# A hybrid encoder layer on 8 cores: sums stored from the residual's buffer, dummy products in the first gaps, the last root on ScalarE, and a new table of orders

## The chip, the cores and the metric

The kernel runs on the 8 cores of one Trainium2 chip. Each core takes 2,048 of the 16,384 tokens and a halo of 128 on either side; the cores exchange nothing. The metric is the device time of the slowest core in microseconds (us). Engines are named as the profile names them: PE (TensorE), PEld (its weight loads), DVE (VectorE), ACT (ScalarE), POOL (GpSimd), SP (SyncE, which here only issues DMAs; SPq in a trace is its queue).

## The reference

```python
h = rmsnorm(x, pre_norm_g)
q, k, v, g_a, u_p, g_p = split(h @ w_in)           # 512, 128, 128, 512, 512, 512 columns
a = banded_attention(q, k, v, rel_bias, sink) * silu(g_a)   # 8 query heads, 2 KV heads, |i-j| <= 128
p = multiscale_pool(u_p, pool_w, pool_scale) * silu(g_p)    # centred means over 2, 4, 8, 16 tokens, minus the token
x = x + rmsnorm(concat(a, p) @ w_out, post_norm_g)
```

x is 16384 x 1024 in float32. `rmsnorm` divides by the root of the mean square plus 1e-6.

## The kernel before, in words

A core has 18 tiles of x (128 tokens each, number e), 16 query blocks (b) and 4 segments (s) of 512 tokens. The order of all work is one list written out by hand, `ORDER_TEXT`. Every engine's program walks this same list and does its own part of each word ("token"), so the list sets the order on every engine at once, while semaphores set when a part may start. The tokens that matter here:

- `xq.e`, `xr.e`, `xs.e`, `xt.e`: square of x tile e on ACT, its root on POOL, its normalising, its transpose on PE (8 products, L533) and copy on DVE. `cast.j`, `wout.k`: weights turned to bf16 on ACT and POOL. `warm.n.i`: n dummy products on PE (L581).
- `k`, `v`, `q`, `u`, `uh`, `ga`, `gp`: the input projections (L577, `uh`, the pool's halo columns, L587, and the forms at L544 to L565). ACT takes the tanh of a gate (L729) and DVE forms the gate (`gate.*`, L791).
- `qk.b.c`: one of 64 steps: scores of head pair c of block b on PE (L606), biased and with the row's extreme taken on DVE (L815), exponential on ACT (L750). It is then transposed, by PE (`pt.b.c`, L616) or by a DMA that SP issues (`dt.b.c`, L473). The result of the exponential has three buffers, so the exponential of pair n waits for the transpose of pair n-3. `pv.b.c` is the product with V, `on.b`, `ot.b` normalise and transpose the attention output (`ot`, L637).
- `yt.s.g`, `wa.s.g.i`: the pooling. The window sums `wa` run on POOL (L979 to L990), the subtraction `yt` on DVE (L802). `post`, `pp`: its small product and what is made of it.
- `oh.t.h`: half h of tile t's output projection on PE (L664), followed by a Square on ACT (L756) that also sums. `sr.t`: the root of tile t's mean square, two instructions on POOL (L915, L917: add, then power -1/2). `of.t`: DVE scales both halves by the root and by `post_norm_g` and writes them to one of two buffers `os_` (L880, twice 128x512). `rs.t`: POOL adds the residual (L1012, 128x1024). `st.t`: SP stores the sum (L457).

Products other than the scores and the attention output land in a ring of 5 banks of PSUM. Which token gets which bank, and which semaphore says that it is free, is worked out from the list: the bank that is released earliest in the list goes to the next taker. So moving a token can change which engine a product waits for.

Loads of x, of residuals and of late weights go through 6 slots in turn. In the kernel before, the word `st.t` makes SP first wait until POOL has added residual t, then load the next content of that slot, then store tile t:

```python
if tok[0] == "st":
    i = LOAD_NO["rs", tok[1]]
    if i + NSLOT < len(LOADS):
        for name, n in slot_freed(LOADS[i]):
            sp.wait_ge(sig[name], n)
        load(i + NSLOT)
    store(tok[1])
```

`SHARED_RS` names tiles 14 and 15, whose last part is split: for tile 14 POOL adds one half and DVE the other (L837); for tile 15 DVE multiplies both halves by `post_norm_g` (L872) before the root is known, and then scales and adds in one instruction for each half (L832).

Of the kernel before, what the change touches and what calls it, by code (L numbers as in the profile page):

```python
# [75 lines left out]
qk.1.1 pt.0.3 edge wa.0.0.0 pt.1.0 cast.10 u.0.1 cast.11 yt.0.0 wa.0.1.0 cast.12 wa.0.1.1
qk.1.2 pv.0.2 on.0 cast.13 u.0.2 cast.14 u.0.3 pv.0.3 k.2 yt.0.1 wa.0.2.0 wa.0.2.1 wout.0
qk.1.3 cast.15 ga.0.0
qk.2.0 wa.0.2.2 gate.ga.0.0 cast.16 pt.1.1 cast.17 pt.1.2 yt.0.2 wa.0.3.0 wa.0.3.1 ga.0.1
qk.2.1 wout.1 pt.1.3 wa.0.3.2 ga.0.2 ga.0.3 gate.ga.0.1 gate.ga.0.2 gate.ga.0.3 pt.2.0 pv.1.0 gp.0.0 pt.2.1  # L80
qk.2.2 pv.1.1 post.0.0 gate.gp.0.0 wa.0.3.3 gp.0.1
qk.2.3 gate.gp.0.1 v.2 pp.0.0 yt.0.3 pp.0.1 on.1 pv.1.2 u.1.0 post.0.1 pv.1.3 dt.3.0 uc.1
# [1000 lines left out]
```

## Time and profile before

| | |
|---|---|
| median of 3 runs | 277.69 us (277.39 to 277.75) |
| profiled execution, its own time | 277.87 us |
| span of its slowest core (core 4) | 276.8 us |
| spans of the other cores | 273.1 to 276.5 us |
| busy on core 4: PE, DVE, ACT, POOL | 246.4 (89%), 185.0 (67%), 178.9 (65%), 146.8 (53%) us |
| PE's share of the chain that ended last | 75% |
| DMA traffic of the core | 52.63 MB |
| dummy products | 32, in four groups of 8 |

The busy time of an engine says what it worked, not whether anything waited for it; the chain that ended last says which work the end hung on. All times of a trace count from the start of the core's span.

### The profile page before, as it was taken

The numbers are of one execution on the slowest core, as the hardware profiler recorded it, in microseconds if no ns is written. First come the engines' busy times: TensorE is split into PE (matmuls) and PEld (weight loads), VectorE is DVE, ScalarE is ACT, GpSimd is POOL, SyncE is SP. The second block draws the span as 40 slices with busy tenths as digits, with TensorE's granted clock in tenths as the row PEclk, the third lists the DMA queues.
The fourth block names the chain that finished last, engine by engine and source line by source line (L and its number), as shares of the span: only waits on it lengthen the run. The fifth ranks groups of instructions, "written<-read, shape, count | busy, mean of one in ns | idle before, by whom it ended". The sixth has DMA issues, their size and how long they took to land.

```text
span 276.8 us, 7440 instructions; the slowest of 8 cores (273.1 to 276.8 us)
## 1 busy us (share of the span) xinstructions
PE 246.4 (89%) x1973; PEld 144.1 (52%) x2002; DVE 185.0 (67%) x453; ACT 178.9 (65%) x459; POOL 146.8 (53%) x201
## 2 busy tenths in 40 slices
...
GB/s 146 310 282 326 273 240 321 315 114 283 260 288 29 261 129 199 188 145 208 280 71 137 203 208 144 129 209 108 254 60 70 28 202 247 198 211 147 76 140 165
DMA packets 55271, 52.63 MB, mean 190 GB/s; under 512 B 40448, under 2 KB 43168, under 8 KB 55232
## 3 DMA queue, kind: packets, MB, share of 16 engines
...
q14 instruction: 21, 0.17, 0.3%
...
## 4 chain that ended last, share of the span: by engine, by line
PE 75%; DMA 7%; issue 5%; SPq 4%; DVE 3%; POOL 2%; ACT 2%; DVEq 0%; POOLq 0%; ACTq 0%
PE ring L577 36%; PE ring L664 17%; PE sS L606 8%; DMA sb_slots<-x_ext 6%; PE ob L629 4%; SPq L420 2%; PE ring L533 2%; PE ring L544 2%; PE ring L553 2%; PE ring L616 2%; SPq L429 2%; PE ring L637 1%; POOL sb_os L1012 1%; DMA y<-sb_os 1%; PE ring L647 1%
## 5 line engine op out<-in xcount | busy, mean ns | idle before, releaser
L577 PE MATMUL ring<-sb_hT,sb_Win_b 128*128 128x512 bf16 (+4 forms) x597 | 112.4, 336 | 1.2 <-DVE sb_nm L815 0.6
L750 ACT ACTIVATE sb_P<-sb_sc,sb_nm 128x385 bf16<-128x385 f32 x128 | 77.9, 610 | 39.0 <-DVE sb_nm L815 32.8
L815 DVE CUSTOM_DVE_ANT_0 sb_sc<-sS,sb_B 128x385 f32<-128x385 f32 x128 | 66.3, 554 | 23.8 <-PE sS L606 18.4
L577 PEld LDWEIGHTS ring<-sb_hT,sb_Win_b 128*128 128x128 bf16 x608 | 54.1, 98 | 46.8 <-issue 2.8
L664 PE MATMUL ring<-sb_Wout_b,sb_G 128*128 128x512 bf16 x243 | 57.6, 379 | 2.2 <-DVE sb_nm L815 0.7
L1012 POOL TENSOR_TENSOR sb_os<-sb_os,sb_slots 128x1024 f32<-128x1024 f32 (+1 forms) x15 | 34.2, 2285 | 9.7 <-DVE sb_os L880 9.7
L664 PEld LDWEIGHTS ring<-sb_Wout_b,sb_G 128*128 128x128 bf16 x256 | 24.0, 98 | 27.3 <-issue 2.5
L606 PE MATMUL sS<-sb_kz,sb_qT 128*128 128x384 bf16 x128 | 32.8, 333 | 1.0 <-DVE sb_nm L815 0.9
L915 POOL TENSOR_SCALAR sb_r<-sb_ms 128x1 f32<-128x1 f32 x16 | 4.8, 299 | 50.3 <-ACT sb_junk L756 49.9
L979 POOL TENSOR_TENSOR sb_ta<-sb_upT 128x527 f32<-128x527 f32 x16 | 17.0, 1063 | 19.1 <-ACT sb_upT L737 10.3
L756 ACT ACTIVATE sb_junk<-ring 128x512 bf16<-128x512 f32 x32 | 18.8, 588 | 12.1 <-PE ring L664 10.8
L880 DVE SCALAR_TENSOR_TENSOR sb_os<-ring,sb_rstd,sb_gpost 128x512 f32<-128x512 f32 x30 | 21.1, 745 | 7.3 <-POOL sb_rstd L917 5.5
L729 ACT ACTIVATE sb_tt<-ring 128x512 f32<-128x512 f32 x32 | 18.7, 587 | 9.5 <-PE ring L577 5.9
L685 ACT ACTIVATE sb_junk<-sb_slots 128x1024 bf16<-128x1024 f32 x18 | 19.0, 1056 | 8.9 <-DMA sb_slots<-x_ext 8.5
L750 ACT ACTIVATION_READ_ACCUMULATOR sb_P<-sb_sc,sb_nm 128x1 f32 x128 | 23.9, 187 | 0.0
L791 DVE SCALAR_TENSOR_TENSOR sb_G<-sb_tt,ring 128x512 bf16<-128x512 f32 x32 | 21.4, 680 | 2.7 <-ACT sb_tt L729 2.7
L629 PEld LDWEIGHTS ob<-sb_v,sb_PT 128*128 128x128 bf16 x384 | 17.2, 98 | 6.8 <-issue 0.7
L774 DVE TENSOR_SCALAR sb_xb<-sb_slots,sb_rstd 128x1024 bf16<-128x1024 f32 x10 | 7.6, 762 | 19.0 <-POOL sb_rstd L911 18.0
L848 DVE TENSOR_TENSOR sb_onorm<-ob,sb_rden 128x512 bf16<-128x512 f32 x16 | 11.1, 692 | 12.5 <-PE ob L629 6.7
L629 PE MATMUL ob<-sb_v,sb_PT 128*128 128x64 bf16 x384 | 19.2, 193 | 0.1
L533 PE MATMUL ring<-sb_ident,sb_xb 128*128 128x128 bf16 x144 | 12.3, 234 | 5.3 <-DVE sb_xb L774 5.3
L781 DVE COPY sb_hT<-ring 128x1024 bf16<-128x1024 bf16 x18 | 12.3, 686 | 6.5 <-PE ring L533 6.5
...
## 6 DMA issues: line engine op xcount, KB each, us to landing
...
```

What stands on the lines that cost most here:

```text
L577: m = pe.matmul(bank(tok)[:, off:off + m_], lhsT=Win_b[:, dk, wcol:wcol + 128], rhs=hT[:, dk, col:col + m_], start=(dk == 0), stop=(dk == 7))
L606: m = pe.matmul(sS[:, g, 1 - g:385 - g], lhsT=qT[s % 2][:, c, (b % 4) * 128:(b % 4 + 1) * 128], rhs=kz[:, g, b * 128:b * 128 + 384], start ...
L629: m = pe.matmul(ob[:, h * 64:(h + 1) * 64], lhsT=PT[:, (n - 1) % NPT, 3 * g + j, :], rhs=v[:, (b + j) % RING_V, 64 * g:64 * g + 64], start ...
L664: m = pe.matmul(bank(tok), lhsT=lhs, rhs=Wout_b[:, ek, half * 512:(half + 1) * 512], start=(ek == 4), stop=(ek == 3))
L685: act.activation(out=junk[:], in_=slot(("xs", e)), func=AF.Square, scale=1.0 / 32.0, accum_out=ms[:, e:e + 1]).then_inc(sig["act_sq"], 1)
L729: act.activation(out=tt[:, (n - 1) % 2, :], in_=bank(tok), func=AF.Tanh, scale=0.5).then_inc(sig["act_tanh"], 1)
L750: act.activation(out=P[:, (n - 1) % 3, 31 + 385 * g:416 + 385 * g], in_=sc[:, g, :], func=AF.Exp, bias=nm[:, g:g + 1], scale=-1.0, accum_o ...
L756: act.activation(out=junk[:, 0:512], in_=bank(tok), func=AF.Square, scale=1.0 / 32.0, accum_out=ms2[:, t, half:half + 1]).then_inc(sig["ac ...
L791: dve.scalar_tensor_tensor(out=G[s % 2][:, c + (4 if which == "gp" else 0), :], in0=tt[:, (n - 1) % 2, :], scalar=1.0, in1=bank(tok[1:]), ...
L815: dve.tensor_tensor_reduce(out=sc[:, g, :], in0=sS[:, g, 0:385], in1=B[:, 4 * g + c, ::-1], scale=-1.0, scalar=3e38, op0=ALU.add, op1=ALU. ...
L880: dve.scalar_tensor_tensor(out=os_[:, t % 2, cols], in0=bank(("oh", t, half)), scalar=rstd2[:, t:t + 1], in1=gpost[:, cols], op0=ALU.mult, ...
L1012: pool.tensor_tensor(out=os_[:, t % 2, 0:n], in0=os_[:, t % 2, 0:n], in1=slot(tok)[:, 0:n], op=ALU.add).then_inc(sig["pool_res"], 1)
```

## The change

Four things change.

1. The sum with the residual is written into the residual's own slot and stored from there. The reload of the slot therefore has to wait until the store has landed (semaphores `os0`, `os1`), and becomes a token of its own, `ld.t`. In return DVE's `of.t` no longer waits for the store of tile t-2, only for POOL's add of it.
2. 40 dummy products more (`warm`: 72 instead of 32), all new ones between the first x tiles and the first score step.
3. The root of tile 15 leaves POOL. ACT computes it: one Sqrt on a small tile right behind the last exponential, whose result is not used, and the real one behind the last Square; DVE adds 1e-6 ahead of it and takes the reciprocal behind it. Tile 14's residual is now added by POOL alone, in two halves.
4. `ORDER_TEXT` is set anew from one end to the other.

```diff
         def store(t):
+            src = slot(("rs", t))
+            if t < 14:
+                sp.wait_ge(sig["pool_res"], t + 1)
+                sp.dma_start(out=y_d[t * 128:(t + 1) * 128, :], in_=src).then_inc(sig[f"os{t % 2}"], 16)
+                return
...
             if tok[0] == "st":
-                i = LOAD_NO["rs", tok[1]]
-                if i + NSLOT < len(LOADS):
-                    for name, n in slot_freed(LOADS[i]):
-                        sp.wait_ge(sig[name], n)
-                    load(i + NSLOT)
                 store(tok[1])
+            elif tok[0] == "ld":
+                t = tok[1]
+                sp.wait_ge(sig[f"os{t % 2}"], 16 * (t // 2 + 1))
+                load(LOAD_NO["rs", t] + NSLOT)
...
+                if tok == ("qk", 15, 3):
+                    act.activation(out=std15[:], in_=rstd[:, 0:1], func=AF.Sqrt).then_inc(sig["act_root"], 1)
...
+                if tok == ("oh", 15, 1):
+                    act.wait_ge(sig["act_sqo"], 32)
+                    act.wait_ge(sig["dve_s15"], 1)
+                    act.wait_ge(sig["act_root"], 1)
+                    act.activation(out=std15[:], in_=ms2[:, 15, 1:2], func=AF.Sqrt, bias=s15[:], scale=1.0).then_inc(sig["act_root"], 1)
...
-            elif kind == "rs" and tok[1] in SHARED_RS:
+            elif kind == "rs" and tok[1] == 15:
...
+                dve.wait_ge(sig["act_root"], 2)
+                dve.reciprocal(out=rstd2[:, t:t + 1], in_=std15[:]).then_inc(sig["dve_root"], 1)
...
+                        if half == 0:
+                            dve.tensor_scalar(out=s15[:], in0=ms2[:, t, 0:1], scalar1=EPS, scalar2=None, op0=ALU.add).then_inc(sig["dve_s15"], 1)
...
                 if t >= 2:
-                    dve.wait_ge(sig[f"os{t % 2}"], 16 * (t // 2))
+                    dve.wait_ge(sig["pool_res"], t - 1)
...
-            elif kind == "sr":
+            elif kind == "sr" and tok[1] < 15:
...
-                pool.tensor_tensor(out=os_[:, t % 2, 0:n], in0=os_[:, t % 2, 0:n], in1=slot(tok)[:, 0:n], op=ALU.add).then_inc(sig["pool_res"], 1)
+                if t == 14:
+                    for half in range(2):
...
+                pool.tensor_tensor(out=slot(tok), in0=os_[:, t % 2, :], in1=slot(tok), op=ALU.add).then_inc(sig["pool_res"], 1)
```

What the table does to an engine is seen at three places. The first is PE between the projection of q for block 0 (128x512 x32) and the first scores (128x384). L533 transposes a tile of x, L544 and L553 are v and k of segment 1, L581 (L579 after the change) the dummy products. Before:

```order
L565 MATMUL ring<-sb_hT,sb_Win_b 128x512 x32
L533 MATMUL ring<-sb_ident,sb_xb 128x128 x16
L544 MATMUL ring<-sb_hT,sb_Win_b 128x256 x8
L533 MATMUL ring<-sb_ident,sb_xb 128x128 x8
L553 MATMUL ring<-sb_Win_b,sb_hT 128x128 x16
L533 MATMUL ring<-sb_ident,sb_xb 128x128 x8
L606 MATMUL sS<-sb_kz,sb_qT 128x384
```

After:

```order
L563 MATMUL ring<-sb_hT,sb_Win_b 128x512 x32
L531 MATMUL ring<-sb_ident,sb_xb 128x128 x8
L579 MATMUL ob<-sb_ident 128x128 x8
L531 MATMUL ring<-sb_ident,sb_xb 128x128 x8
L542 MATMUL ring<-sb_hT,sb_Win_b 128x256 x8
L579 MATMUL ob<-sb_ident 128x128 x20
L551 MATMUL ring<-sb_Win_b,sb_hT 128x128 x16
L579 MATMUL ob<-sb_ident 128x128 x12
L531 MATMUL ring<-sb_ident,sb_xb 128x128 x16
L604 MATMUL sS<-sb_kz,sb_qT 128x384
```

The 40 new dummy products stand in three groups between tile 5's transpose and tile 7's, and the last two transposes come together, right ahead of the scores.

The second place is SP's queue from block 5 to block 8. L473 (L472) is the transposing DMA, L457 (L445) the store of a tile, L429 (L427) and L437 (L435) loads into a slot. Before:

```order
L473 DMA_TRANSPOSE sb_PT<-sb_P 128x6x128 [waits act_exp,pe_group] x4
L437 DMA sb_slots<-x_ext 128x1024 [waits pool_xb]
L429 DMA sb_slots<-x_ext 128x1024 [waits pool_res]
L457 DMA y<-sb_os 128x1024 [waits pool_res]
L473 DMA_TRANSPOSE sb_PT<-sb_P 128x6x128 [waits act_exp,pe_group]
L429 DMA sb_slots<-x_ext 128x1024 [waits pool_res]
L457 DMA y<-sb_os 128x1024 [waits pool_res]
L473 DMA_TRANSPOSE sb_PT<-sb_P 128x6x128 [waits act_exp,pe_group] x6
L429 DMA sb_slots<-x_ext 128x1024 [waits pool_res]
L457 DMA y<-sb_os 128x1024 [waits pool_res]
```

After:

```order
L427 DMA sb_slots<-x_ext 128x1024 [waits pool_xb]
L445 DMA y<-sb_slots 128x1024 [waits pool_res]
L472 DMA_TRANSPOSE sb_PT<-sb_P 128x6x128 [waits act_exp,pe_group]
L435 DMA sb_slots<-x_ext 128x1024 [waits os0]
L472 DMA_TRANSPOSE sb_PT<-sb_P 128x6x128 [waits act_exp,pe_group] x2
L445 DMA y<-sb_slots 128x1024 [waits pool_res]
L472 DMA_TRANSPOSE sb_PT<-sb_P 128x6x128 [waits act_exp,pe_group] x5
L427 DMA sb_slots<-x_ext 128x1024 [waits os1]
L472 DMA_TRANSPOSE sb_PT<-sb_P 128x6x128 [waits act_exp,pe_group] x3
L445 DMA y<-sb_slots 128x1024 [waits pool_res]
L427 DMA sb_slots<-x_ext 128x1024 [waits os0]
L445 DMA y<-sb_slots 128x1024 [waits pool_res]
```

The first store now stands one transpose ahead of its reload, and the reload (`waits os0`) stands ahead of the transposes of pairs 5.2 and 5.3. The store of tile 2 and its reload stand directly behind each other, ahead of the transposes of block 8.

The third place is ACT's end: L750 (L748) is an exponential, L756 a Square of `oh`. Before:

```order
L750 ACTIVATE sb_P,sb_den<-sb_sc,sb_nm 128x385 x2
L756 ACTIVATE sb_junk,sb_ms<-ring 128x512
L750 ACTIVATE sb_P,sb_den<-sb_sc,sb_nm 128x385 x2
L756 ACTIVATE sb_junk,sb_ms<-ring 128x512
L750 ACTIVATE sb_P,sb_den<-sb_sc,sb_nm 128x385 x2
L756 ACTIVATE sb_junk,sb_ms<-ring 128x512 x5
```

After:

```order
L748 ACTIVATE sb_P,sb_den<-sb_sc,sb_nm 128x385 x2
L756 ACTIVATE sb_junk,sb_ms<-ring 128x512
L748 ACTIVATE sb_P,sb_den<-sb_sc,sb_nm 128x385 x2
L751 ACTIVATE sb_std<-sb_rstd 128x1
L756 ACTIVATE sb_junk,sb_ms<-ring 128x512 x5
L763 ACTIVATE sb_std<-sb_ms,sb_s 128x1
```

The first Sqrt (L751) stands between the last exponential and the Square of tile 13's second half; the second (L763) is ACT's last instruction.

## Rows read from the trace of the kernel before

**Rows 1.** Cores of the profiled execution: span and mean granted clock.

```profile
core 0: 276.5 us, clock 0.996
...
core 4: 276.8 us, clock 0.984
```

**Rows 2.** Windows of core 4: busy of PE, PEld, DVE, ACT, POOL; granted clock; DMA.

```profile
28.00:34.00 6.00, 3.60 (x23) 1.67 (x22) 1.78 (x3) 4.34 (x9) 1.84 (x5) 1.00 1.01 281
34.00:40.00 6.00, 3.11 (x40) 2.49 (x41) 2.77 (x5) 3.30 (x8) 2.42 (x6) 0.95 1.02 222
40.00:42.00 2.00, 1.87 (x12) 1.24 (x12) 1.22 (x3) 0.95 (x1) 0.00 (x0) 0.50 1.08 282
42.00:44.00 2.00, 1.54 (x4) 0.73 (x6) 1.33 (x5) 1.51 (x6) 0.79 (x2) 0.50 1.05 271
44.00:46.00 2.00, 2.00 (x7) 0.82 (x6) 0.22 (x1) 0.25 (x1) 0.56 (x1) 0.50 1.06 381
```

**Rows 3.** Timeline of core 4, PE: a group of dummy products (start, us, ...).

```profile
16.02 0.61 PE L581 MATMUL ob<-sb_ident 128*128 128x128 bf16 x8
```

**Rows 4.** Instructions of line 587 (`uh`) on core 0, and what PE waited for.

```profile
L587 PE MATMUL ring<-sb_hT,sb_Win_b x32: 168/170/171, 53.1 to 53.9; 128*128 128x16 bf16 x32
...
  ACT sb_Win_b L700: 1.0, 1
```

**Rows 5.** Timeline of core 4, PE: start, us, operation, idle before and releaser.

```profile
170.47 0.81 PE L664 MATMUL ring<-sb_Wout_b,sb_G 128*128 128x512 bf16 x3 [0.57 <-DVE sb_G L791]
...
197.68 1.67 PE L664 MATMUL ring<-sb_Wout_b,sb_G 128*128 128x512 bf16 x7 [0.69 <-DVE sb_nm L815]
...
221.16 0.38 PE L637 MATMUL ring<-sb_ident,sb_onorm 128*128 128x128 bf16 x4 [1.34 <-DVE sb_G L791]
```

**Rows 6.** Timeline of core 4, DVE and POOL: pooling subtractions, and a residual add.

```profile
161.03 0.68 DVE L802 SCALAR_TENSOR_TENSOR sb_yT<-sb_ta,sb_upT 128x512 bf16<-128x512 f32 x1
...
204.82 2.75 DVE L802 SCALAR_TENSOR_TENSOR sb_yT<-sb_ta,sb_upT 128x512 bf16<-128x512 f32 x1 [0.17 <-POOL sb_ta L979]
...
204.67 2.35 POOL L1012 TENSOR_TENSOR sb_os<-sb_os,sb_slots 128x1024 f32<-128x1024 f32 x1
```

**Rows 7.** Timeline of core 4, SP's queue: transposes of pairs 5.2 and 8.0.

```profile
126.32 1.92 SPq L473 DMA_TRANSPOSE sb_PT<-sb_P  x1
...
161.69 1.21 SPq L473 DMA_TRANSPOSE sb_PT<-sb_P  x1
```

**Rows 8.** Issue to landing: stores (line 457), then transposes (line 473).

```profile
DMA to landing us min/median/max: 2.6/5.8/8.5
...
DMA to landing us min/median/max: 2.7/3.5/8.6
```

**Rows 9.** Timeline of core 4, ACT: exponential 6.1, and the tanh behind 8.3.

```profile
135.02 0.62 ACT L750 ACTIVATE sb_P<-sb_sc,sb_nm 128x385 bf16<-128x385 f32 x1 [1.96 <-DMA sb_PT<-sb_P]
...
170.42 0.60 ACT L729 ACTIVATE sb_tt<-ring 128x512 f32<-128x512 f32 x1 [2.11 <-DVE sb_G L791]
```

**Rows 10.** Timeline of core 4, ACT, start of the kernel: its load of tables.

```profile
4.00 1.28 ACT L677 ACT_TABLE_LOAD   x1 [4.00 <-issue]
```

**Rows 11.** Timeline of core 4, the end, by start.

```profile
260.99 0.19 ACT L750 ACTIVATION_READ_ACCUMULATOR sb_P<-sb_sc,sb_nm 128x1 f32 x1
261.43 0.60 ACT L756 ACTIVATE sb_junk<-ring 128x512 bf16<-128x512 f32 x1 [0.25 <-PE ring L664]
...
263.27 4.67 POOL L1012 TENSOR_TENSOR sb_os<-sb_os,sb_slots 128x1024 f32<-128x1024 f32 x2
263.40 1.41 DVE L880 SCALAR_TENSOR_TENSOR sb_os<-ring,sb_rstd,sb_gpost 128x512 f32<-128x512 f32 x2 [1.55 <-POOL sb_rstd L917]
...
269.16 1.41 DVE L880 SCALAR_TENSOR_TENSOR sb_os<-ring,sb_rstd,sb_gpost 128x512 f32<-128x512 f32 x2 [0.90 <-POOL sb_rstd L917]
...
271.92 1.04 POOL L917 TENSOR_TENSOR sb_rstd<-sb_r,sb_nhalf 128x1 f32<-128x1 f32 x1
...
273.13 1.41 DVE L832 SCALAR_TENSOR_TENSOR sb_os<-ring,sb_rstd,sb_slots 128x512 f32<-128x512 f32 x2 [0.59 <-POOL sb_rstd L917]
```

More of the change, by code:

```diff
@@ L76 @@
[L76 to L82, printed above, removed]
@@ new lines @@
+qk.0.0 xr.9 q.0.3 q.1.0
+qk.0.1 q.1.1 xs.9 pt.0.0
+qk.0.2 q.1.2 cast.6 pt.0.1 cast.7 xt.9 pv.0.0 pt.0.2 cast.8 cast.9
+qk.0.3 q.1.3 pv.0.1
+qk.1.0 uh edge u.0.0
+qk.1.1 pt.0.3 wa.0.0.0 cast.10 cast.11 cast.12 yt.0.0 u.0.1 pt.1.0 wa.0.1.0 wa.0.1.1 on.0 cast.13 pv.0.2
+qk.1.2 yt.0.1 wa.0.2.0 wa.0.2.1 pv.0.3 wa.0.2.2 u.0.2 u.0.3 k.2
+qk.1.3 ga.0.0
+qk.2.0 cast.14 ga.0.1 cast.15 wout.0 gate.ga.0.0 cast.16 pt.1.1 cast.17 wout.1
+qk.2.1 pt.1.2 yt.0.2 ga.0.2 wa.0.3.0 pt.1.3 ga.0.3 pt.2.0 gp.0.0 gate.ga.0.1 gate.ga.0.2 pv.1.0 pv.1.1
@@ new lines @@
+qk.4.0 dt.3.3 ga.1.3 gp.1.0 xr.11 gate.ga.1.1 gate.ga.1.2 ot.2 wout.6 gate.ga.1.3
+qk.4.1 wout.7 gate.gp.1.0 wa.1.3.0 wa.1.3.1 xs.11 oh.0.0 xt.10 pv.3.2 pv.3.3 pp.1.0 on.3 oh.0.1 wa.1.3.2 xr.12
+qk.4.2 gp.1.1 sr.0 dt.4.0 wa.1.3.3
+qk.4.3 oh.1.0 oh.1.1 xs.12 of.0 sr.1 gate.gp.1.1 ot.3 xq.13 xr.13 pv.4.0
+qk.5.0 of.1 gp.1.2 xt.11 xt.12
+qk.5.1 dt.4.1 dt.4.2 rs.0 gp.1.3 oh.2.0 yt.1.3
+qk.5.2 dt.4.3 post.1.1 pp.1.1 dt.5.0 oh.2.1 uc.2 gate.gp.1.2 gate.gp.1.3 xs.13 pv.4.1
+qk.5.3 q.2.0 on.4 pv.4.2
+qk.6.0 st.0 pv.4.3 q.2.1 q.2.2
@@ new lines @@
+qk.8.0 dt.8.2 xs.14 ga.2.1
+qk.8.1 gate.ga.2.0 wa.2.2.2 wa.2.3.0 v.3 wa.2.3.1 dt.8.3 oh.5.0
+qk.8.2 ga.2.2
+qk.8.3 yt.2.3 ga.2.3 wa.2.3.2 rs.4 pv.7.3 wa.2.3.3 gate.ga.2.1 oh.5.1 on.7 xq.16 gate.ga.2.2 gate.ga.2.3 oh.6.0 xt.14
+qk.9.0 st.4 of.5 gate.gp.2.0 gp.2.0 gp.2.1 xt.15
+qk.9.1 xr.15 xr.16 gp.2.2 ld.3 ld.4 sr.5 dt.9.0 xt.16 dt.9.1
+qk.9.2 pv.8.0 xq.17 gate.gp.2.1 dt.9.2 xs.15 gp.2.3 ot.7 pv.8.1 pp.2.0 pv.8.2 xs.16 xr.17 dt.9.3
+qk.9.3 post.2.0 on.8 dt.10.0 pv.8.3 gate.gp.2.2 q.3.0 gate.gp.2.3 uc.3 oh.6.1
@@ L254, in slot_freed @@
         return [("pool_wout", NTH[tok])]
-    return [("pool_res", NTH[tok])]
+    raise KeyError(tok)
 HT_DONE = {}
@@ L500, in sp_program @@
         sp.wait_ge(sig["os1"], 16 * 8)
-        for t in SHARED_RS:
+        for t in (14, 15):
             sp.wait_ge(sig[f"oh{t % 2}"], 16)
```

151 lines of the change are left out of this document (61 added, 90 removed).

## The prediction

> **What bounds the kernel now.** I read the page first, then cores, windows, and PE's timeline with its idle times, and last the chain's end. PE is busy 89% of the span and makes up 75% of the chain that ended last, so between about 50 and 257 us a gain has to come out of PE's own idle time or its clock; work taken off another engine is worth nothing there by itself. Three stretches are different.
>
> The opening: PE has work for only 3.60 of the 6 us from 28 and 3.11 of the next 6, since it waits for x and its normalising. Behind that gap core 4 goes from granted clock 1.00 to 0.50, that is from 2.4 to 1.2 GHz, for the three windows from 40 to 46, with 1.87 + 1.54 + 2.00 = 5.41 us busy at half speed [rows 2]. The reader should see that the cores don't agree: core 0 ran at a mean clock of 0.996 and core 4 at 0.984, and yet they end 0.3 us apart [rows 1]. Core 0 lost no clock; it lost 1.0 us in front of `uh`, where PE waited for a cast of weights [rows 4]. A delay of the opening reaches the end whole, since PE has hardly a gap behind it that could swallow it.
>
> The middle: PE's timeline has few stalls. The three above half a us that the new order can touch are those at 170.5 (0.57), 197.7 (0.69) and 221.2 (1.34) [rows 5].
>
> The end, from about 257: PE runs out of work and the chain goes through the tiles' roots on POOL, the scaling on DVE, the add on POOL and the store [rows 11].
>
> **The change, part by part.**
>
> *Dummy products.* A group of 8 took 0.61 us [rows 3], 0.076 each, so 40 cost at most 3.05 us of PE. The idle time of the 12 us from 28 is 2.40 + 2.89 = 5.29 us [rows 2], and the new groups stand inside it, around segment 1's k and v. I cost them at nothing; what hides them is PE's wait for x tiles 6 to 8. If that cover is gone on a core whose x comes early, some of the 3.05 us is on the path. What they can save is half of the 5.41 us that ran at half speed, 2.7 us, on core 4. The slowest core is what counts, though. Core 0 lost no clock, and it ends at 276.5, so the end moves by 0.3 from the clock alone. The rest depends on core 0's wait of 1.0 for the cast [rows 4], whose order against the other words is new too; nothing of before shows how much of it goes, so I take half, 0.5. Opening: **-0.8**, between -0.3 (core 0 unchanged) and -2.7 (every core gains what core 4 can).
>
> *PE's stalls in the middle.* At 170.5 the projection of tile 6 waits for its bank, which the gate ga.2.1 on DVE frees. That gate was late because a pooling subtraction ahead of it ran at the same time as POOL's residual add and took some four times as long: such a subtraction takes 0.68 alone and took 2.75 beside an add of 2.35 at 204.8 [rows 6]. In the new list the subtraction yt.2.2 stands well ahead of the add of tile 4, so the two no longer meet. At 197.7 tile 7's second half waited for a bank that block k.4's copies on ACT freed, and these stand behind an exponential; k.4 now comes later and the product takes another bank. At 221.2 the transpose of block 11 waited for gate ga.3.0; now that gate and the next stand ahead of step 12.1, and the transpose follows a bank that the copy of block 10 frees. All three go by the list: 0.57 + 0.69 + 1.34 = **-2.6**, between 0 (each stall comes back at another place) and -2.6.
>
> *Store from the slot.* On DVE the wait of `of.t` for a store falls away; it ended no wait on the path in the rows that I took, so I cost it at nothing. On SP a wait is added: the reload stands behind the store's landing, 2.6 to 8.5 us after issue, 5.8 in the middle [rows 8], and behind the waiting reload stand the transposing DMAs of the coming pairs. The exponential of pair n waits for the transpose of pair n-3, and the products of PE stand behind the exponentials, so this queue is short of slack where the exponentials already waited for it: exponential 6.1 waited 1.96 us for a transpose that SP had issued at 126.3 [rows 7, 9]. There, a load and store 0 (each half a MB) now stand ahead of transpose 5.1, and reload 0 with its wait ahead of 5.2. Store 0 is issued some 3 us ahead of reload 0, which leaves up to 2.8 of the median 5.8 as wait. I take **+1.0**, between 0 (the store lands in 2.6) and +2.8. The second such place is store 2 and reload 2, one directly behind the other ahead of transpose 8.0. That transpose was issued at 161.7. Store 2 can go out when exponential 7.3 is done and transposed, at about 158, lands at about 164, and 8.0 would be issued 2.5 to 4.7 us later than before. ACT has 2.11 us of slack a little behind exponential 8.3 [rows 9], where it waits for DVE anyway, so 4.7 - 2.1 = 2.6 is the worst; I take **0**, as PE keeps a list of other products ready there. The other reloads stand where SP has no transpose that anything is waiting for.
>
> *The end.* ACT ends its last exponential at 260.99 + 0.19 = 261.18, and the Square of tile 13's second half begins at 261.43, having waited 0.25 for PE [rows 11]. The new Sqrt stands between them and needs its table: the load took 1.28 us at the kernel's start [rows 10], and a small instruction on ACT takes about 0.19. So the Square begins at 261.18 + 1.28 + 0.2 = 262.66, late by 1.23. What is late next: the root of tile 13 on POOL (1.23 later), then POOL's two adds, which began directly behind that root at 263.27 and took 4.67, so they end at 264.50 + 4.67 = 269.17 instead of 267.94; then tile 14's root, and DVE's scaling of tile 14, which began 1.22 after the adds' end (269.16) and so begins at 270.39 and ends at 271.80. Behind it DVE multiplies tile 15's two halves (a pair like the 1.41 of these rows) to 273.2, takes the reciprocal (0.2), and scales and adds, 1.41, to 274.8; with gaps 275.0. Before, this ended at 273.13 + 1.41 = 274.54. In return the end loses DVE's add for tile 14 and POOL's root of 1.04 at 271.92, which DVE had waited 0.59 us for. Sum **+0.5**. If the load delayed nothing, the same chain would end 1.23 + 0.2 earlier, that is at 273.6, -0.95. If the scaling of tile 15 has to wait for POOL's second half of tile 14, it is +1.5.
>
> Here the Trainium skill speaks against the change. "ScalarE: Activation LUTs", section "What ACT_TABLE_LOAD costs", puts a switch of tables at 1283 ns of load and about 1380 ns of drain. The row has 1.28 and agrees with the first number; no row here shows a drain, as ACT had nothing ahead of it at the kernel's start. By the page's whole price the end would be an estimated +1.9 instead of +0.5, and the forecast 277.2.
>
> *Sum.* -0.8 - 2.6 + 1.0 + 0 + 0.5 = -1.9. Against the profiled execution's own time of 277.87 that is 276.0; that execution lay 0.18 above the median of 277.69, so against the median it is **275.8 us**.
>
> **The rivals.**
>
> *SP's queue blocks (slower).* Reload 0 costs its +2.8 and reload 2 its +2.6, since SP does nothing else while it waits, and stores with loads in flight land late. For it: an exponential of before already waited 1.96 us for a transpose, and a store's landing of 8.5 exists [rows 8, 9]. Against it: the median is 5.8, and behind store 0 the list has a step of work. Sum -0.8 - 2.6 + 5.4 + 0.5 = +2.5: **280.2 us**. It decides from the point at which the two reloads together cost more than 1.0 + 1.9 = 2.9 us.
>
> *The end gains in full.* The last products of PE leave room for the table, or tile 13 is not the chain; the end gives -0.95. Sum -4.35 + 1.0 = -3.35, with the clock as above: **274.3 us**. For it: DVE waited for POOL's root 0.59 and 0.90 us [rows 11], and this goes. Against it: the working above, where the load stands exactly ahead of a Square with 0.25 of slack.
>
> *Nothing to measure.* The stalls that go come back as others, since PE's next wait is for the same exponentials, and core 0 keeps its late cast, so that of the sum only the opening's -0.3 is left: **277.4 us**. For it: the kernel's stalls add up to 1% of the span only, and a table set anew has 64 steps in which to make others.
>
> *The table costs twice.* ACT was idle ahead of its first load [rows 10]; between an exponential and a Square it must run empty and fill again. If that costs as much as the load once more, 1.28 us on the same chain, the forecast becomes 275.8 + 1.3 = **277.1 us**, just at the edge of what can be told from before. The page named above gives just this rule, and the trace agrees with its load alone.
>
> **How the numbers follow.** Forecast 0.36, end in full 0.20, nothing to measure 0.14, table twice 0.08, SP's queue 0.22. A change of 0.2%, 0.55 us, is about what a measurement of this kernel can tell from none. The table's case lies on that bound and counts half on either side. Faster by more than 0.2% is 0.36 + 0.20 + 0.04 = 0.60, within it 0.14 + 0.04 = 0.18, slower 0.22. The range takes in all but the outer part of SP's queue and of the opening's -2.7: 273.4 to 279.0.
>
> **What would show it.** In the changed profile: granted clock 1.00 in all windows from 28 to 48 on every core (the dummies do their work), or 0.50 in some (they don't); `uh` earlier than 53.1 on core 0. No stall above 0.5 us on PE at the first half of tile 6, second half of tile 7 and at the transpose of block 11; a stall elsewhere in the middle is the step "goes by the list" failing. On SP, the time between store 0's issue and reload 0's, and of store 2 and reload 2; exponentials 6.1 and 8.3 with their waits for a transpose, and PE's stalls behind them. At the end, the table load between the last exponential and tile 13's second Square, and the distance of that Square from the last store. The forecast is wrong if the reloads block more than one transpose that an exponential waits for, if the new list makes a stall of a microsecond or more of its own, or if the load of the table hides.

## The result, and the profile after

The changed kernel took 274.54 us (median of 4 runs, 274.22 to 275.40) against 277.72 for the kernel before beside it: ratio 0.9895, 95% interval 0.9871 to 0.9918, 3.2 us less. Forecast were 275.8 and 1.9 less. The profiled execution took 274.84. In some executions of any kernel here the cores of one die show a lower clock and the time is 15 us or more longer; every median and ratio below leaves those out.

Its cores, as in [rows 1]:

```profile
core 0: 273.6 us, clock 0.988
...
core 2: 273.7 us, clock 0.994
...
core 4: 270.4 us, clock 0.996
```

Core 4, slowest before, is 6.4 us shorter, and the slowest is now core 2, which had ended at 274.1. The metric takes the maximum of eight cores, so one core's gain says little. To compare kernels I cut every core's span at two places: the first halo product (line 587, 585 in the changed kernel) and the start of the last exponential pair (step 15.3). Means over the eight cores, in us, before and after: opening 52.6 and 52.0, middle 205.5 and 202.5, end 17.0 and 17.5. So the middle gave 3.0, the opening 0.6, and the end took 0.5.

**Opening.** The windows of core 4, in the order of [rows 2]:

```profile
34.00:40.00 6.00, 4.82 (x75) 4.44 (x73) 2.86 (x5) 2.38 (x5) 0.81 (x3) 1.00 1.05 234
40.00:42.00 2.00, 1.49 (x10) 0.61 (x7) 1.49 (x5) 1.92 (x6) 0.79 (x2) 1.00 1.05 284
42.00:44.00 2.00, 2.00 (x13) 0.99 (x11) 0.96 (x3) 1.68 (x5) 0.40 (x1) 1.00 1.05 386
```

and of core 0:

```profile
42.00:44.00 2.00, 2.00 (x6) 0.73 (x5) 0.21 (x2) 1.62 (x5) 0.00 (x0) 0.50 1.04 373
44.00:46.00 2.00, 2.00 (x9) 0.90 (x8) 0.62 (x3) 0.60 (x1) 0.70 (x1) 0.69 1.04 326
```

The new products fill the stretch from 34 to 40 (busy 4.82 instead of 3.11), and core 4 keeps 2.4 GHz. Core 0 still falls to 1.2 GHz, as does core 3; before, six of eight cores fell. Core 0's halo products, as in [rows 4], now wait for no cast, and yet start at 53.5 instead of 53.1: what the wait gave, the clock took.

```profile
L585 PE MATMUL ring<-sb_hT,sb_Win_b x32: 169/169/172, 53.5 to 54.3; 128*128 128x16 bf16 x32
```

**Middle.** [rows 5] had three stalls of PE. Two more idle times stood at 208 in the same trace:

```profile
208.20 0.32 PE L606 MATMUL sS<-sb_kz,sb_qT 128*128 128x384 bf16 x1 [0.79 <-DVE sb_nm L815]
208.68 0.32 PE L606 MATMUL sS<-sb_kz,sb_qT 128*128 128x384 bf16 x1 [0.16 <-DVE sb_nm L815]
```

In the changed kernel, core 4 from 160 to 218 us, one idle time is left:

```profile
216.76 1.44 PE L551 MATMUL ring<-sb_Win_b,sb_hT 128*128 128x128 bf16 x23 [0.35 <-DVE sb_G L856]
```

The pooling subtraction that had met an add, as in [rows 6] (DVE, then POOL, whose 5.13 are two adds in a row). It starts 1.91 us into the pair, so it meets only the end of the first add:

```profile
199.75 1.00 DVE L807 SCALAR_TENSOR_TENSOR sb_yT<-sb_ta,sb_upT 128x512 bf16<-128x512 f32 x1
...
197.84 5.13 POOL L1020 TENSOR_TENSOR sb_slots<-sb_os,sb_slots 128x1024 f32<-128x1024 f32 x2
```

SP's queue on core 2, around store 0 and its reload, as in [rows 7], and the exponentials 6.0 and 6.1 there, as in [rows 9]:

```profile
122.64 0.38 SPq L445 DMA_DIRECT2D y<-sb_slots  x1
123.17 1.93 SPq L472 DMA_TRANSPOSE sb_PT<-sb_P  x1
129.52 0.33 SPq L435 DMA_DIRECT2D sb_slots<-x_ext  x1
130.01 1.22 SPq L472 DMA_TRANSPOSE sb_PT<-sb_P  x1
...
130.27 0.62 ACT L748 ACTIVATE sb_P<-sb_sc,sb_nm 128x385 bf16<-128x385 f32 x1 [3.03 <-DMA sb_PT<-sb_P]
135.20 0.62 ACT L748 ACTIVATE sb_P<-sb_sc,sb_nm 128x385 bf16<-128x385 f32 x1 [2.66 <-DMA sb_PT<-sb_P]
```

Reload 0 stands 6.9 us behind store 0 (4.8 to 7.1 on the eight cores), and transpose 5.2 behind it. Of the two exponentials that wait, only 6.1 needs transpose 5.2. 6.0 needs transpose 5.1, which SP issued at 123.17, ahead of the reload; its wait of 3.03 is that transpose landing late, not SP's wait. Core 2's middle is 203.9, the shortest is core 7's with 201.4.

The second place of the forecast, store 2 and reload 2 ahead of transpose 8.0, on core 5, with exponential 8.3, which needs that transpose (rows: store 2, reload 2, store 3, transpose 8.0, exponential 8.3, and PE behind it):

```profile
155.54 0.51 SPq L445 DMA_DIRECT2D y<-sb_slots  x1
160.65 0.33 SPq L427 DMA_DIRECT2D sb_slots<-x_ext  x1
161.07 0.38 SPq L445 DMA_DIRECT2D y<-sb_slots  x1
161.61 1.97 SPq L472 DMA_TRANSPOSE sb_PT<-sb_P  x1
...
167.84 0.62 ACT L748 ACTIVATE sb_P<-sb_sc,sb_nm 128x385 bf16<-128x385 f32 x1 [3.55 <-DMA sb_PT<-sb_P]
...
170.57 3.65 PE L575 MATMUL ring<-sb_hT,sb_Win_b 128*128 128x384 bf16 x32 [0.55 <-DVE sb_G L796]
175.32 0.61 PE L531 MATMUL ring<-sb_ident,sb_xb 128*128 128x128 bf16 x8 [1.10 <-DVE sb_os L883]
```

Reload 2 stands 5.1 us behind store 2. Six of the eight cores wait at exponential 8.3. From exponential 8.2 to 10.0 the other seven cores take 22.2 us, with waits of up to 1.64 at 8.3; core 5, with 3.55, takes 24.1. So a wait at 8.3 costs what exceeds about 1.7.

**End**, core 2, as in [rows 10, 11]:

```profile
257.26 0.19 ACT L748 ACTIVATION_READ_ACCUMULATOR sb_P<-sb_sc,sb_nm 128x1 f32 x1
257.47 1.28 ACT L751 ACT_TABLE_LOAD   x1
258.76 0.20 ACT L751 ACTIVATE sb_std<-sb_rstd 128x1 f32<-128x1 f32 x1
258.87 0.58 ACT L756 ACTIVATE sb_junk<-ring 128x512 bf16<-128x512 f32 x1
...
260.69 4.67 POOL L1020 TENSOR_TENSOR sb_slots<-sb_os,sb_slots 128x1024 f32<-128x1024 f32 x2
...
266.56 1.41 DVE L883 SCALAR_TENSOR_TENSOR sb_os<-ring,sb_rstd,sb_gpost 128x512 f32<-128x512 f32 x2 [0.89 <-POOL sb_rstd L920]
...
269.61 1.41 DVE L837 SCALAR_TENSOR_TENSOR sb_slots<-ring,sb_rstd,sb_slots 128x512 f32<-128x512 f32 x2 [0.17 <-DVE sb_rstd L832]
```

Counted from the start of step 15.3's exponentials (256.14 here, 259.87 before), tile 13's Square begins 2.73 us behind it instead of 1.56, POOL's adds 4.55 instead of 3.40, tile 14's scaling 10.42 instead of 9.29, the last scaling 13.47 instead of 13.26. A delay of 1.15 runs down the chain, and the two instructions fewer on POOL and DVE give back 0.9. To the end of the last scaling it is 14.67 us before and 14.88 after as a mean, within 0.02 on each core: 0.21 more. The rest of the 0.5 lies behind it, in the last stores: from the last scaling to the end of the span it is 2.1 to 2.9 us before and 2.4 to 3.3 after.

### The profile page after: what moved, and what is told of

Its sections match the earlier page's. It is cut to its first block, busy times and chain, and to the rows that moved or that the text cites. A ratio compares the mean times of both kernels' runs of the same rounds, so it can differ in the third digit from the quotient of the medians.

```text
span 273.7 us, 7552 instructions; the slowest of 8 cores (269.1 to 273.7 us)
## 1 busy us (share of the span) xinstructions
PE 249.6 (91%) x2042; PEld 146.6 (54%) x2042; DVE 179.8 (66%) x454; ACT 180.1 (66%) x462; POOL 147.8 (54%) x200
## 4 chain that ended last, share of the span: by engine, by line
PE 75%; DMA 9%; issue 5%; DVE 4%; ACT 2%; POOL 2%; ACTq 0%; SPq 0%; DVEq 0%; POOLq 0%
PE ring L575 32%; PE ring L662 15%; PE sS L604 6%; PE ob L627 4%; DMA sb_PT<-sb_P 3%; DMA sb_upT<-onehot 3%; PE ring L542 3%; PE ring L551 3%; PE ring L563 3%; DMA y<-sb_slots 2%; PE ring L531 2%; PE ring L614 2%; PE ob L579 1%; PE ring L635 1%; PE ring L645 1%
## 5 line engine op out<-in xcount | busy, mean ns | idle before, releaser
L748 ACT ACTIVATE sb_P<-sb_sc,sb_nm 128x385 bf16<-128x385 f32 x128 | 78.0, 611 | 44.0 <-DVE sb_nm L820 26.4
L662 PE MATMUL ring<-sb_Wout_b,sb_G 128*128 128x512 bf16 x256 | 60.0, 379 | 0.1
L1020 POOL TENSOR_TENSOR sb_slots<-sb_os,sb_slots 128x1024 f32<-128x1024 f32 x14 | 33.3, 2392 | 2.7 <-DVE sb_os L883 2.7
L918 POOL TENSOR_SCALAR sb_r<-sb_ms 128x1 f32<-128x1 f32 x15 | 4.5, 302 | 50.7 <-ACT sb_junk L756 50.4
L604 PE MATMUL sS<-sb_kz,sb_qT 128*128 128x384 bf16 x128 | 31.8, 327 | 0.0
L756 ACT ACTIVATE sb_junk<-ring 128x512 bf16<-128x512 f32 x32 | 18.8, 589 | 11.4 <-PE ring L662 10.8
L748 ACT ACTIVATION_READ_ACCUMULATOR sb_P<-sb_sc,sb_nm 128x1 f32 x128 | 24.1, 188 | 0.0
L982 POOL TENSOR_TENSOR sb_ta<-sb_upT 128x527 f32<-128x527 f32 x16 | 17.5, 1096 | 11.7 <-ACT sb_upT L735 10.3
L912 POOL TENSOR_SCALAR sb_r<-sb_ms 128x1 f32<-128x1 f32 x18 | 4.5, 250 | 33.1 <-ACT sb_junk L683 32.7
L779 DVE TENSOR_SCALAR sb_xb<-sb_slots,sb_rstd 128x1024 bf16<-128x1024 f32 x10 | 7.8, 784 | 17.5 <-POOL sb_rstd L914 11.9
L627 PEld LDWEIGHTS ob<-sb_v,sb_PT 128*128 128x128 bf16 x384 | 16.3, 98 | 5.4 <-issue 0.5
L627 PE MATMUL ob<-sb_v,sb_PT 128*128 128x64 bf16 x384 | 18.2, 193 | 0.3 <-DVE sb_onorm L849 0.3
## 6 DMA issues: line engine op xcount, KB each, us to landing
sb_G<-w_in SPq DMA_DIRECT2D x4, 512.0 KB, 13.2
```

What stands on the lines that cost most here:

```text
L604: m = pe.matmul(sS[:, g, 1 - g:385 - g], lhsT=qT[s % 2][:, c, (b % 4) * 128:(b % 4 + 1) * 128], rhs=kz[:, g, b * 128:b * 128 + 384], start ...
L627: m = pe.matmul(ob[:, h * 64:(h + 1) * 64], lhsT=PT[:, (n - 1) % NPT, 3 * g + j, :], rhs=v[:, (b + j) % RING_V, 64 * g:64 * g + 64], start ...
L662: m = pe.matmul(bank(tok), lhsT=lhs, rhs=Wout_b[:, ek, half * 512:(half + 1) * 512], start=(ek == 4), stop=(ek == 3))
L748: act.activation(out=P[:, (n - 1) % 3, 31 + 385 * g:416 + 385 * g], in_=sc[:, g, :], func=AF.Exp, bias=nm[:, g:g + 1], scale=-1.0, accum_o ...
L756: act.activation(out=junk[:, 0:512], in_=bank(tok), func=AF.Square, scale=1.0 / 32.0, accum_out=ms2[:, t, half:half + 1]).then_inc(sig["ac ...
L1020: pool.tensor_tensor(out=slot(tok), in0=os_[:, t % 2, :], in1=slot(tok), op=ALU.add).then_inc(sig["pool_res"], 1)
```

## The experiments

Ratios are to the kernel before, run beside each; the last three columns are means over eight cores of one profiled execution, in us. These means carry a spread of their own: the changed kernel, x3, x4, y3 and z1 have the same opening word for word, and it lies between 51.4 and 52.9; the middle is the same in the changed kernel, x2, x3, x4 and y4, and lies between 201.8 and 203.1.

| kernel | ratio (95% interval) | opening | middle | end |
|---|---|---|---|---|
| before | 1 | 52.6 | 205.5 | 17.0 |
| changed, first time | 0.9895 (0.9871 to 0.9918) | 52.0 | 202.5 | 17.5 |
| x1 changed, again | 0.9885 (0.9860 to 0.9910) | 52.0 | 202.2 | 17.7 |
| x2 without the 40 dummies | 0.9906 (0.9888 to 0.9924) | 53.1 | 201.8 | 17.5 |
| x3 end as before | 0.9854 (0.9834 to 0.9874) | 51.4 | 203.1 | 16.7 |
| x4 table load later | 0.9851 (0.9834 to 0.9867) | 51.9 | 202.7 | 16.4 |
| y1 before, three words moved | 0.9926 (0.9901 to 0.9950) | 53.0 | 203.4 | 17.0 |
| y2 before, with 40 dummies | 0.9969 (0.9944 to 0.9995) | 52.1 | 205.0 | 16.8 |
| y3 changed, stored from os_ | 1.0179 (1.0159 to 1.0200) | 52.9 | 209.6 | 17.5 |
| y4 changed, 16 dummies more | 0.9869 (0.9853 to 0.9885) | 52.0 | 202.0 | 17.5 |
| z1 changed, two reloads later | 0.9877 (0.9857 to 0.9897) | 51.7 | 202.0 | 17.6 |
| z2 x4, y4 and z1 together | 0.9802 (0.9776 to 0.9829) | 51.9 | 201.6 | 16.3 |
| z3 changed code, old table | 1.0069 (1.0049 to 1.0089) | 52.1 | 206.1 | 17.4 |

**x1**, the changed kernel again, is the one that x2 to x4 stand beside: 275.06 us.

> The changed kernel as it is, timed beside the three next ones so that they can be compared on one chip. All theories expect it where it was, 274.5 within 0.5, that is 3.2 us below the kernel before.

**x2**

```diff
-... xt.5 warm.8.4 xq.7 ... xq.9 warm.8.5 warm.12.6 xs.8 v.1 warm.12.7 xt.7 xt.8
+... xt.5 xq.7 ... xq.9 xs.8 v.1 xt.7 xt.8
```

> The changed kernel without the 40 new dummy products, all else the same. Theory A (the gain sits in PE's stalls between 50 and 257 us, the dummies bring little on the slowest core): 0.3 to 1.2 us above the changed kernel, with a granted clock near 0.50 between 40 and 46 us on five or six cores instead of two; halo product to the end of the span stays near 219 to 221.5 us on each core. Rival B (the gain is the clock that the dummies keep): 2 us or more above the changed kernel, most of the 3.2 us gone.

Measured: 275.39, 0.3 above x1 by the medians and 0.6 by the ratios, with intervals that overlap; the opening is 1.1 longer as a mean, and all eight cores fell to 0.50 to 0.54. Core 5:

```profile
40.00:42.00 2.00, 0.96 (x9) 0.99 (x10) 1.35 (x2) 1.32 (x3) 0.04 (x1) 0.53 1.03 268
42.00:44.00 2.00, 1.81 (x8) 0.63 (x6) 1.66 (x5) 0.78 (x3) 0.75 (x2) 0.50 1.05 333
44.00:46.00 2.00, 2.00 (x6) 0.65 (x5) 0.00 (x0) 1.21 (x5) 0.69 (x1) 0.50 1.05 385
```

So the dummies do their work and are not the gain: without them some 2.6 of the 3.2 us are still there by the ratio.

**x3**: ScalarE's two Sqrts, DVE's sum and reciprocal go; `sr.15` is POOL's again, one word earlier in the table, and tile 14's second half DVE's.

```diff
-                if tok == ("qk", 15, 3):
-                    act.activation(out=std15[:], in_=rstd[:, 0:1], func=AF.Sqrt).then_inc(sig["act_root"], 1)
...
-            elif kind == "sr" and tok[1] < 15:
+            elif kind == "sr":
```

> The changed kernel with the end as before: the last root on POOL, no Sqrt on ScalarE, and tile 14's second half added by VectorE. Theory A (the table load delays tile 13's second Square by 1.23 us, and this outweighs what the end saves): 0.3 to 0.7 us below the changed kernel, from the last exponential to the end 0.5 us shorter on each core. Rival C (the root on ScalarE is worth its load): above the changed kernel by 0.5 or more.

Measured: 273.96, 1.1 below x1 by the medians and 0.9 by the ratios, with intervals that overlap; the end is 0.7 to 1.0 shorter. More than expected, in the direction of theory A: this part of the change made the kernel slower. That its middle is 0.9 longer than x1's is no part of the edit. It sits at reload 2: exponential 8.3 waits 3.54 to 4.77 us for transpose 8.0 on cores 5 to 7, and exponential 8.2 to 10.0 takes 24.0 to 25.3 us there instead of 22.2.

**x4**

```diff
-                if tok == ("qk", 15, 3):
+                if tok == ("oh", 13, 1):
                     act.activation(out=std15[:], in_=rstd[:, 0:1], func=AF.Sqrt).then_inc(sig["act_root"], 1)
```

> The changed kernel with the unused Sqrt, and with it the table load, moved from behind the last exponential to behind the Square of tile 13's second half, where ScalarE then waits for PE. Theory A: the load is hidden, that Square begins some 1.3 us earlier, POOL's adds and tile 14's scaling follow, and the time falls by 1.0 to 1.4 us, to about 273.3. Rival D (the end hangs on PE's products and not on tile 13's root, or the switch costs as much again beyond its row): less than 0.4 us.

Measured: 273.74, 1.3 below x1 by the medians and 0.9 by the ratios. To the end of the last scaling it is 13.73 us on every core, 1.15 less than in the changed kernel. ScalarE on core 4:

```profile
255.16 0.60 ACT L754 ACTIVATE sb_junk<-ring 128x512 bf16<-128x512 f32 x1 [0.26 <-PE ring L662]
255.66 0.19 ACT L754 ACTIVATION_READ_ACCUMULATOR sb_junk<-ring 128x1 f32 x1
255.87 1.28 ACT L758 ACT_TABLE_LOAD   x1
...
257.16 0.20 ACT L758 ACTIVATE sb_std<-sb_rstd 128x1 f32<-128x1 f32 x1
...
257.75 0.60 ACT L754 ACTIVATE sb_junk<-ring 128x512 bf16<-128x512 f32 x1 [0.39 <-PE ring L662]
```

The same load costs nothing here: the Square behind it waits another 0.39 for PE. Rival D falls.

**y1**

```diff
-... pv.7.2 yt.2.2 wa.2.3.0 / ... gp.2.0 rs.4 on.7 ...
+... pv.7.2 yt.2.2 rs.4 wa.2.3.0 / ... gp.2.0 on.7 ...
-... k.4 rs.7 post.2.3 / qk.11.1 yt.3.0 wa.3.1.0
+... k.4 post.2.3 / qk.11.1 yt.3.0 rs.7 wa.3.1.0
-qk.12.0 sr.8 u.3.3 yt.3.2 / ... pv.11.1 gate.ga.3.0 pv.11.2
+qk.12.0 sr.8 u.3.3 gate.ga.3.0 yt.3.2 / ... pv.11.1 pv.11.2
```

> The kernel before with three words of its table moved and nothing else; PE's own order is the same to the last product. The add of tile 4 goes ahead of the pooling windows wa.2.3.0, the add of tile 7 behind the subtraction yt.3.0, the gate ga.3.0 ahead of the subtraction yt.3.2. Theory A (PE's stalls came from VectorE being late, in two cases since its subtraction ran beside POOL's add): the stalls of 0.57 at 170.5, 0.79 + 0.16 at 208.2 and 1.34 at 221.2 go, the two subtractions of 2.52 and 2.75 us take 0.7, and the time falls by 2.4 to 2.9 us. Rival E (stalls only move, since PE is fed by the exponentials): less than 1 us, with new stalls of the same sum behind the old places.

Measured: 275.98, 1.8 below by the medians and 2.1 by the ratio, the middle 2.1 shorter; short of the 2.4 expected. The subtraction ahead of the stall at 170.5, with POOL's add, as it was before, on core 4:

```profile
167.20 2.52 DVE L802 SCALAR_TENSOR_TENSOR sb_yT<-sb_tb,sb_upT 128x512 bf16<-128x512 f32 x1
...
166.82 2.35 POOL L1012 TENSOR_TENSOR sb_os<-sb_os,sb_slots 128x1024 f32<-128x1024 f32 x1
```

The two subtractions of core 4 in y1:

```profile
167.08 0.69 DVE L802 SCALAR_TENSOR_TENSOR sb_yT<-sb_tb,sb_upT 128x512 bf16<-128x512 f32 x1
203.98 0.69 DVE L802 SCALAR_TENSOR_TENSOR sb_yT<-sb_ta,sb_upT 128x512 bf16<-128x512 f32 x1 [0.17 <-POOL sb_ta L979]
```

and all that is left of PE's idle time from 160 to 222:

```profile
196.61 1.89 PE L664 MATMUL ring<-sb_Wout_b,sb_G 128*128 128x512 bf16 x8 [0.48 <-ACT sb_kz L706]
218.55 0.38 PE L637 MATMUL ring<-sb_ident,sb_onorm 128*128 128x128 bf16 x4 [0.89 <-DVE sb_onorm L848]
```

The stalls at 170.5 and 208.2 are gone whole, since subtraction and add no longer meet. The one at 221 fell from 1.34 to 0.89: with the gate in time, the transpose next waits for DVE's normalising of block 11. Moving one word cured a cause there, not the stall. Rival E holds in part for that one and falls for the others. The stall at 197.7, which none of the three words touches, is still there, with 0.48.

**y2**: in the kernel before.

```diff
-... q.0.0 xt.5 xq.7 ... xt.6 k.1 xq.8 / xr.8 xs.8 bias xt.7 v.1 xq.9 xr.9 xt.8
+... q.0.0 xt.5 warm.8.4 xq.7 ... xt.6 k.1 xq.8 warm.8.5 warm.12.6 / xr.8 xs.8 bias xt.7 v.1 xq.9 xr.9 warm.12.7 xt.8
```

> The kernel before with the 40 dummy products at the places where the changed kernel has them, and nothing else. Theory A: the clock is kept on most cores, the halo product begins 0.3 to 1.2 us earlier as a mean over the cores, and the slowest core gains 0.2 to 1.0 us. Rival B (the dummies are the gain): 2 us or more.

Measured: 277.05, 0.7 below by the medians and 0.9 by the ratio of 0.9969; three cores instead of six with a low clock, opening 0.5 shorter. As theory A has it.

**y3**

```diff
-            src = slot(("rs", t))
+            src = os_[:, t % 2, :]
...
-                sp.wait_ge(sig[f"os{t % 2}"], 16 * (t // 2 + 1))
+                sp.wait_ge(sig["pool_res"], t + 1)
                 load(LOAD_NO["rs", t] + NSLOT)
...
-                    dve.wait_ge(sig["pool_res"], t - 1)
+                    dve.wait_ge(sig[f"os{t % 2}"], 16 * (t // 2))
```

> The changed kernel with sums written to and stored from the two output buffers as before; the reloads, still words of their own, wait only for POOL's add, and VectorE's scaling waits for the store of tile t-2 again. Theory A (storing from the slot costs SP its waits for landing, in the forecast 1.0 us at blocks 5 and 6, and brings nothing on VectorE): 0 to 1.0 us below the changed kernel, with transposes 5.2 and 8.0 issued earlier. Rival F (VectorE's wait for the store was worth something, and its removal is part of the gain): above the changed kernel, with stalls of PE behind VectorE's scaling.

Measured: 282.88, 5.1 above the kernel before and some 8 above the changed one. Theory A was wrong by far here. DVE, SP and PE of core 4:

```profile
160.51 1.41 DVE L884 SCALAR_TENSOR_TENSOR sb_os<-ring,sb_rstd,sb_gpost 128x512 f32<-128x512 f32 x2 [7.76 <-DMA y<-sb_os]
...
155.17 0.52 SPq L445 DMA_DIRECT2D y<-sb_os  x1
...
163.48 0.96 PE L604 MATMUL sS<-sb_kz,sb_qT 128*128 128x384 bf16 x2 [6.23 <-DVE sb_nm L820]
```

The new table puts store 2 behind transpose 7.3, and DVE's scaling of tile 4, which needs that store's buffer, directly behind it, into step 7.3. DVE waits 7.76 us with the scores of the next steps behind it, and SP, whose transposes need their exponentials, cannot be quicker. In the changed kernel the same scaling starts at 152.15 without a wait.

**y4**

```diff
-... v.1 warm.12.7 xt.7 xt.8
+... v.1 warm.12.7 xt.7 warm.16.8 xt.8
```

> The changed kernel with 16 dummy products more, between the last two transposes ahead of the first scores, where PE still waits 1.18 us for x. Theory A (in the changed kernel the slowest cores are those that still fall to a granted clock of 0.50 from 42 us): the clock stays at 1.00 on all cores, the halo product begins no later anywhere, and the slowest core gains 0.3 to 1.5 us. Rival G (the slowest core is one whose x or weights come late): within 0.4 us of the changed kernel, or slower if the products delay the scores.

Measured: 274.12 and a ratio 0.0016 below x1's, inside either interval. All eight cores stay at 1.00, and the opening's mean is what it was, 52.0. No gain from the clock can be told here, neither in that mean nor in the time, as rival G has it.

**z1**

```diff
-... dt.5.1 ld.0 sr.2 ... dt.5.2 pv.5.1 / qk.6.2 dt.5.3 xq.14
+... dt.5.1 sr.2 ... dt.5.2 pv.5.1 / qk.6.2 dt.5.3 ld.0 xq.14
-... pv.6.2 ld.2 k.3 ... yt.2.2 dt.8.1 wa.2.2.1
+... pv.6.2 k.3 ... yt.2.2 dt.8.1 ld.2 wa.2.2.1
```

> The changed kernel with two words moved: the reload of slot 0 behind transpose 5.3 instead of ahead of 5.2, the reload of slot 2 behind transpose 8.1 instead of ahead of 8.0. Theory A (SP's wait for a store's landing delays transposes that exponentials wait for): transposes 5.2 and 8.0 are issued 2 to 6 us earlier, halo product to last exponential falls to 201.4 to 202 us on every core from a mean of 202.3, and the slowest core gains 0.3 to 1.5 us. Rival H (what differs between the cores there comes from the load on the DMA engines and not from SP's wait): within 0.3 us of the changed kernel.

Measured: 274.31, ratio 0.9877. The queue does what it should; core 2, where the three transposes 5.1 to 5.3 now come in one run and the reload behind them:

```profile
123.46 6.73 SPq L472 DMA_TRANSPOSE sb_PT<-sb_P  x3
130.29 0.53 SPq L435 DMA_DIRECT2D sb_slots<-x_ext  x1
```

The middle's mean, 202.0, lies inside the spread of the same middle without the edit, and against x1 the time can't be told apart. The two places tell more than the mean.

At reload 0 the edit gave nothing. Exponential 6.1 waits for no transpose on any core, but 6.0 still does, for transpose 5.1, which stood ahead of the reload all along: 3.56 us on core 2, 1.84 on core 0, the two cores at 202.5. From the halo products to exponential 7.0 it is 91.3 us as a mean, in x1 as in z1.

At reload 2 the wait is gone, here on core 5 (stores 2 and 3, transposes 8.0 and 8.1, exponential 8.3):

```profile
155.75 0.98 SPq L445 DMA_DIRECT2D y<-sb_slots  x2
158.43 3.08 SPq L472 DMA_TRANSPOSE sb_PT<-sb_P  x2
...
164.78 0.62 ACT L748 ACTIVATE sb_P<-sb_sc,sb_nm 128x385 bf16<-128x385 f32 x1 [0.28 <-DVE sb_nm L820]
```

No core of z1 or z2 waits for transpose 8.0, and exponential 8.2 to 10.0 takes 22.2 us on all sixteen. With reload 2 ahead of that transpose (the changed kernel, x1 to x4, y4), 17 of 48 cores take 22.3 to 25.3; the means of the six executions are 0.1 to 1.0 above 22.2. So theory A's mechanism holds for reload 2 and falls for reload 0. Why transpose 5.1 lands late on some cores is open; rival H was not tested by itself.

**z2**: the edits of x4, y4 and z1 in one kernel.

> The changed kernel with the unused Sqrt behind tile 13's second Square, 16 dummy products more ahead of the last transpose of the opening, and the two reloads moved as in the kernel beside it. If the three pieces add up: about 1.1 from the end, 0.3 to 1 from the opening and 0.3 to 1 from the reloads, that is 272.5 to 273.0. If they share the same slowest core: about 273.5.

Measured: 271.93, ratio 0.9802: 5.5 us below the kernel before by the ratio, and at the ratios' quotient with x1 (0.992) 2.3 below the changed one. That is below the 272.5 expected at best, though inside what the three pieces add up to (1.7 to 3.1). The end is 16.3 and seven of the eight middles are 201.4 to 201.6, the eighth 202.1.

**z3**: the changed code with the old table, and `ld.t` put ahead of `st.(t+1)`, for t from 0 to 9.

```diff
-qk.5.3 pv.4.3 rs.1 on.4 st.0 q.2.0 rs.2 / ... sr.3 st.1 xq.14
+qk.5.3 pv.4.3 rs.1 on.4 st.0 q.2.0 rs.2 / ... sr.3 ld.0 st.1 xq.14
```

> The changed kernel with the table of the kernel before: sums stored from the slot and the last root on ScalarE, but the old order and 32 dummy products; each reload stands directly ahead of the next store. Theory A (the table is the gain, the rest costs): 0.5 to 1.5 us above the kernel before, the end 0.5 us longer and the middle where it was or up to 1 us longer through SP's waits. Rival I (part of the gain comes from VectorE no longer waiting for stores, whatever the table): 0.5 us or more below the kernel before.

Measured: 279.38, ratio 1.0069, 1.7 above the kernel before by the medians and 1.9 by the ratio, more than theory A's 1.5. The profiled execution, the fastest of the six, has end +0.4 and middle +0.6. All of PE's stalls are back, here on core 5 three of them:

```profile
169.16 1.89 PE L663 MATMUL ring<-sb_Wout_b,sb_G 128*128 128x512 bf16 x8 [0.56 <-DVE sb_G L797]
...
206.89 0.32 PE L605 MATMUL sS<-sb_kz,sb_qT 128*128 128x384 bf16 x1 [0.80 <-DVE sb_nm L821]
...
219.86 0.38 PE L636 MATMUL ring<-sb_ident,sb_onorm 128*128 128x128 bf16 x4 [1.34 <-DVE sb_G L797]
```

The middle loses at reload 6, which stands ahead of transpose 12.3: exponential 13.2 waits 2.19 to 3.28 us for that transpose on all eight cores, at most 0.47 before. Rival I falls as put; a gain on VectorE smaller than that loss would not show here, and another place for the reloads was not tried. With the old table the change is a loss; with the new table and the old buffers (y3) it is a larger one. Only both together win.

## Why the prediction came out, step by step

**Direction and place** held: PE's stalls in the middle carry the gain, and the time lay between 273.4 and 279.0. The sum was 1.3 us too cautious.

**The opening, -0.8.** The mean over the cores moved by -0.6, which is near the forecast and no test of it, as kernels with the same opening differ by more. That the slowest core would be one that dummies don't help was half right: core 0's wait for the cast went, but its clock fell instead. x2 and y2 put the dummies at 1.1 and 0.5 of mean opening, and at 0.6 and 0.9 of the time by the ratios.

**PE's stalls, -2.6: this is the term that was mis-sized.** The three stalls went as worked out, and a fourth place, 0.79 and 0.16 at 208.2 us, which I had not counted, went as well: 0.57 + 0.69 + 1.34 + 0.95 = 3.55 in all on core 4, against one new idle time of 0.35; the middle's mean fell by 3.0. I had the reason in hand. A subtraction of 2.75 beside an add made DVE's next scores late, and I used it for the stall at 170.5 only, though the row that I cited was the one ahead of 208.2. y1, where both go once add and subtraction are apart, shows them to be one mechanism. The shortest middles, which no late transpose touches much, say the same: 204.8 before, 202.6 in y1, 201.4 in the changed kernel.

**SP's reloads, +1.0 and 0: the places were the wrong way round.** Reload 0 was to cost 1.0. It stood 4.8 to 7.1 us behind store 0 and made exponential 6.1 wait up to 2.66, but with the reload moved (z1) block 7 begins no earlier: nothing that can be measured. Reload 2 was put at 0, "as PE keeps a list of other products ready there". That step failed. Core 5's exponential 8.3 waited 3.55, PE stalled for 0.55 and 1.10 behind it, and the stretch took 1.8 longer; in x3 a core waited 4.77 and lost 3.1. The +2.6 worked out as the worst was a fair price for one core (the slack is some 1.7, not 2.11), and only the mean, 0.1 to 1.0 over six executions, is small. So that the sum came out as near as it did is partly luck: the term for reload 0 stood in for reload 2's. The rival at 280.2 fell: reload 0 cost nothing that can be measured, and reload 2 its 2.6 or more on two of 48 cores only.

**DVE's wait for the store, costed at nothing: this step failed as put.** With the old table nothing contradicts it (z3 as a whole gains nothing). But I priced it by a trace of the old table. The new table relies on its absence; with it back the kernel loses some 8 us (y3). A wait that ends no stall today can be what an order has to respect.

**The end, +0.5.** +0.5 as a mean, but the chain that was added up, to the last scaling, grew by 0.21 on every core where 0.46 was worked out; 0.3 came from the last stores, which were no term, so the match is partly luck. The delays were right: the Square came 1.17 late where 1.23 was worked out, POOL's adds 1.15, tile 14's scaling 1.13. x4 puts the load's place at 1.15 on every core, and its chain is 0.94 shorter than before, the 0.95 worked out for a load that delays nothing. x3 shows that without this part the end would be 0.7 to 1.0 shorter.

**The table that costs twice.** It doesn't: the load starts 0.02 us behind the last exponential's read (257.26 + 0.19, 257.47) and the Sqrt right behind it. The Trainium skill ("ScalarE: Activation LUTs", section "What ACT_TABLE_LOAD costs") gives 1283 ns for the load, which the row has, and some 1380 ns of drain, which no row here shows; the measurement decides.
